# Group A's three-tap convolution: two of three channel chunks done by GpSimd in place of VectorE

**Profile.** One profiled execution on the slowest core, in us unless ns is written; L12 is line 12 of the kernel. 1 busy time (PEld: TensorE's weight loads), 2 busy tenths in 40 slices (PEclk: granted clock), 3 DMA queues, 4 the chain that ended last, 5 costly groups with the idle time before them and its releaser, 6 DMA issues.

```text
span 375.8 us, 7265 instructions; the slowest of 8 cores (369.5 to 375.8 us)
## 1 busy us (share of the span) xinstructions
PE 319.8 (85%) x2365; PEld 162.8 (43%) x2400; DVE 240.2 (64%) x466; ACT 163.0 (43%) x350; POOL 64.1 (17%) x124
## 2 busy tenths in 40 slices
PE   0497277978998999999997999999979999989992
PEld 0363036434457445445453444445534444444440
DVE  0632274267999673279999732589996621688974
ACT  3554024298232234498252334793242323961331
POOL 3215870001210111001200221003002101001021
PEclk9999859889999999999999999999999999999998
DMA  6999999999959559696500278993001559600014
GB/s 182 281 329 308 260 255 209 166 207 208 143 119 231 166 118 320 142 247 213 135 35 0 105 144 185 221 292 62 0 3 56 183 143 241 222 3 0 2 54 169
DMA packets 26484, 59.75 MB, mean 159 GB/s; under 512 B 3280, under 2 KB 12128, under 8 KB 26432
## 3 DMA queue, kind: packets, MB, share of 16 engines
q1 hardware_dynamic: 19728, 46.07, 41.0%
q0 software_dynamic: 5856, 12.52, 20.6%
q10 hardware_dynamic: 864, 0.69, 0.7%
HBM read 57.38 MB, written 12.34 MB: 186 GB/s over the span
## 4 chain that ended last, share of the span: by engine, by line
PE 46%; DVE 23%; issue 13%; DMA 9%; ACT 3%; POOL 2%; SPq 1%; DVEq 1%; ACTq 1%; POOLq 0%
PE pb L417 23%; PE pb L505 12%; DMA stg<-w_in 7%; PE pb L430 3%; DVE acc L1062 3%; DVE hT L983 2%; DVE sza L1067 2%; DMA ud<-ubuf 2%; DVE p L1023 2%; DVE cb L1050 2%; DVE acc L1058 1%; DVE u L1101 1%; PE pb L517 1%; DVE yy L1095 1%; DVE u L1107 1%
## 5 line engine op out<-in xcount | busy, mean ns | idle before, releaser
L417 PE MATMUL pb<-hT,win 128*128 128x512 bf16 (+1 forms) x788 | 179.3, 381 | 6.6 <-DVE win L989 4.0
L417 PEld LDWEIGHTS pb<-hT,win 128*128 128x128 bf16 x816 | 78.9, 100 | 96.0 <-issue 13.9
L505 PE MATMUL pb<-wout,u 128*128 128x512 bf16 x249 | 56.6, 379 | 6.6 <-DVE u L1071 3.5
L816 ACT ACTIVATE yq<-stg 128x1024 bf16<-128x1024 f32 x17 | 18.0, 1057 | 57.8 <-DVE stg L1124 57.8
L505 PEld LDWEIGHTS pb<-wout,u 128*128 128x128 bf16 x256 | 24.7, 98 | 36.5 <-issue 9.4
L785 ACT ACTIVATE p<-pb,nmx 128x256 bf16<-128x256 f32 x64 | 30.0, 509 | 3.3 <-DVE nmx L1014 3.3
L1014 DVE TENSOR_REDUCE nmx<-pb 128x2 f32<-128x512 f32 x32 | 20.6, 685 | 14.7 <-PE pb L441 14.6
L1124 DVE TENSOR_TENSOR stg<-stg,pb 128x512 f32<-128x512 f32 x34 | 22.9, 684 | 11.2 <-PE pb L505 10.6
L1115 DVE SCALAR_TENSOR_TENSOR stg<-stg,rs,gfin 128x1024 f32<-128x1024 f32 (+1 forms) x18 | 21.9, 1223 | 10.8 <-POOL rs L1347 10.8
L404 PE MATMUL pb<-idb,xh 128*128 128x128 bf16 x136 | 12.1, 240 | 19.2 <-DVE xh L963 19.2
L1344 POOL TENSOR_SCALAR rs<-ss 128x1 f32<-128x1 f32 x17 | 5.0, 296 | 123.6 <-ACT yq L816 123.6
(11 more groups left out here) (147 smaller groups left out, 395.7 us busy)
## 6 DMA issues: line engine op xcount, KB each, us to landing
stg<-xp SPq DMA_DIRECT2D x16, 512.0 KB, 12.9
yp<-stg SPq DMA_DIRECT2D x15, 512.0 KB, 2.8
xpr<-xp SPq DMA_DIRECT2D x14, 512.0 KB, 9.0
stg<-w_in SPq DMA_DIRECT2D x13, 512.0 KB, 13.7
u<-ud SPq DMA_DIRECT2D x27, 135.0 KB, 4.6
win<-w_in POOLq DMA_DIRECT2D x3, 1024.0 KB, 27.8
stg<-w_mem SPq DMA_DIRECT2D x4, 512.0 KB, 11.8
wout<-w_out POOLq DMA_DIRECT2D x1, 2048.0 KB, 49.9
```

Of the source, the lines that this page charges most:

```text
L417: i = pe.matmul(p[:, cols], lhsT=win[:, c, k, :], rhs=hT[b % 2][:, k, cols], start=(k == 0), stop=(k == 7))
L505: i = pe.matmul(banks[t, half][:], lhsT=o[:, k, t * 128:(t + 1) * 128], rhs=wout[:, k, half * 512:(half + 1) * 512], start=(k == 0), stop= ...
L816: act.activation(out=yq[2], in_=x_res((b, t))[0], func=AF.Square, accum_out=ss2[:, n % 4:n % 4 + 1]).then_inc(c_sq2, 1)
```

**Old kernel.**

- time, median of 3 executions: 378.15 us
- the profiled execution, its own time: 377.41 us
- its span on the slowest core (core 4): 375.8 us
- TensorE busy (matmuls): 319.8 us, 85% of the span
- VectorE busy: 240.2 us, 64%
- ScalarE busy: 163.0 us, 43%
- GpSimd busy: 64.1 us, 17%
- the chain that ended last: TensorE, VectorE: 46% and 23% of the span

**Reference program.**

```python
h = rmsnorm(x, g_norm)
bg_a, cg_a, v_a, z_a, a_b, g_b, z_b, q_x, z_x = split(h @ w_in)
conv_a, new_ctx_a = causal_dwconv(ctx_a, cg_a * v_a, w_conv_a, b_conv_a)   # 3 taps, per channel
out_a = bg_a * conv_a * silu(z_a)                                          # 384 channels
out_b = silu(layernorm(causal_dwconv31(a_b * sigmoid(g_b)))) * silu(z_b)   # 384 channels
out_x = cross_attn(q_x, k, v) * silu(z_x)                                  # 256 channels
y = rmsnorm(x + concat(out_a, out_b, out_x) @ w_out, g_final)
```

**Patch.** GpSimd takes the taps of chunks 0 and 1 in each of the four blocks. It has them as five instructions, since each of the last two taps is a multiplication into a scratch tile `tap` and an addition into `acc`. VectorE keeps the gate (`gate_a_out`) and the product (`out_a`), and the whole of chunk 2. GpSimd's place for chunk 0 is ahead of the layer norm's reciprocal square root, and for chunk 1 behind it. On VectorE `out_a(b, 1)` moves behind `ln_elem(b)`; a new semaphore `g_acc` tells VectorE that a chunk's taps are done.

```diff
@@ -212,6 +212,7 @@
         szb_s = pT_home[:, 0:384].rearrange("p (j w) -> p j w", w=128)
         yy_s = pT_home[:, 384:768].rearrange("p (j w) -> p j w", w=128)
         yq_s = pT_home[:, 768:1152].bitcast(BF16).rearrange("p (a j w) -> p a j w", a=2, j=3)
+        tap = ubuf[:].rearrange("p a b -> p (a b)")[:, 0:1024].bitcast(F32)
         cb_s = cb[:, 0:480].rearrange("p (j s w) -> p j s w", j=3, s=16)
         pb = [es.enter_context(nc.psum_tensor("pb%d" % i, [128, 512], F32)) for i in range(8)]
 
@@ -227,7 +228,7 @@
         v_maxs, v_pns, v_pts, v_om, v_outxs = sem("score_max_s"), sem("p_norm_s"), sem("p_turned_s"), sem("o_masked_s"), sem("out_x_s")
         g_rsn, g_lnr, g_lnrs, g_rs2 = sem("x_rsqrt"), sem("ln_rsqrt"), sem("ln_rsqrt_s"), sem("out_rsqrt")
         c_first = sem("act_first")
-        g_set, g_self, g_w4 = sem("pool_set"), sem("pool_self"), sem("conv_taps")
+        g_set, g_self, g_w4, g_acc = sem("pool_set"), sem("pool_self"), sem("conv_taps"), sem("conv_a_acc")
         d_idf, d_gfin, d_cst, d_sca, d_scb, d_wout, d_zero = (sem("dma_" + n) for n in ("ident", "gfin", "cst", "sca", "scb", "wout", "zero"))
         d_x = [sem("dma_x%d" % i) for i in range(4)]
         d_wa = [sem("dma_wa%d" % i) for i in range(3)]
@@ -993,6 +994,8 @@
                 j.then_inc(v_win, 1)
 
             def glu(b, j):
+                if b:
+                    on.wait_ge(g_acc, by2(b - 1, 1))
                 if b == 1:
                     on.wait_ge(d_uw0[j], 16)
                 elif b:
@@ -1044,6 +1047,8 @@
                 bv = cb[:, 0:514]
                 if b or j:
                     on.wait_ge(v_self, own[0])
+                if j:
+                    on.wait_ge(g_acc, by2(b, j - 1))
                 dve.tensor_copy(out=bv[:, 0:2], in_=cvh[:, j, :])
                 on.wait_ge(c_cg, by3(b, j))
                 on.wait_ge(*full("v", b, j))
@@ -1052,23 +1057,30 @@
                 dve.tensor_copy(out=cvh[:, j, :], in_=bv[:, 512:514]).then_inc(v_cgv, 1)
 
             def conv_a(b, j):
+
                 bv = cb[:, 0:514]
-                if b == 0 and j == 0:
-                    on.wait_ge(d_small[3], 16)
                 n = step(dve.tensor_scalar(out=acc[:], in0=bv[:, 0:512], scalar1=cst[:, C_WCA + 3 * j:C_WCA + 3 * j + 1],
                                            scalar2=cst[:, C_BCA + j:C_BCA + j + 1], op0=ALU.mult, op1=ALU.add))
                 for k in (1, 2):
                     on.wait_ge(v_self, n)
                     n = step(dve.scalar_tensor_tensor(out=acc[:], in0=bv[:, k:k + 512], scalar=cst[:, C_WCA + 3 * j + k:C_WCA + 3 * j + k + 1],
                                                       in1=acc[:], op0=ALU.mult, op1=ALU.add))
+                gate_a_out(b, j)
+                on.wait_ge(v_self, n)
+                out_a(b, j)
+
+            def gate_a_out(b, j):
+                z = sza[j % 2]
                 on.wait_ge(c_za, by3(b, j))
                 on.wait_ge(*full("bg", b, j))
-                z = sza[j % 2]
                 dve.tensor_tensor(out=z[:], in0=z[:], in1=bank_of("bg", b, j)[:], op=ALU.mult).then_inc(v_bgz, 1)
-                on.wait_ge(v_self, n)
+
+            def out_a(b, j):
                 on.wait_ge(v_bgz, by3(b, j))
+                if j < 2:
+                    on.wait_ge(g_acc, by2(b, j))
                 on.wait_ge(*full("conv", b, 2))
-                dve.tensor_tensor(out=outT[:, j, :], in0=acc[:], in1=z[:], op=ALU.mult).then_inc(v_outa, 1)
+                dve.tensor_tensor(out=outT[:, j, :], in0=acc[:], in1=sza[j % 2][:], op=ALU.mult).then_inc(v_outa, 1)
 
             def ln_var(st, done, sums):
 
@@ -1289,7 +1301,8 @@
                     mask_o_s(g0)
                 turned_p(b, 2)
                 norm_p(b, 3)
-                conv_a(b, 0)
+                gate_a_out(b, 0)
+                out_a(b, 0)
                 on.wait_ge(*full("lnst", b))
                 if b:
                     on.wait_ge(*full("lnm", b - 1))
@@ -1307,10 +1320,11 @@
                 for jx in range(2):
                     attn_out(b, jx)
                 conv_a_in(b, 1)
-                conv_a(b, 1)
                 if g0 is not None:
                     score_max_s(g0 + 1)
+                gate_a_out(b, 1)
                 ln_elem(b)
+                out_a(b, 1)
                 if nxt:
                     copy_h(*nxt[2])
                 if g0 is not None:
@@ -1360,6 +1374,39 @@
                 c = slice(C_WC4 + 32 * j, C_WC4 + 32 * j + 32)
                 pool.tensor_tensor(out=w4[:, 32 * j:32 * j + 32, :], in0=cst[:, C_E4:C_E4 + 32].unsqueeze(1).to_broadcast([128, 32, 32]),
                                    in1=cst[:, c].unsqueeze(2).to_broadcast([128, 32, 32]), op=ALU.mult).then_inc(g_w4, 1)
+
+            def conv_a(b, j):
+
+                bv = cb[:, 0:514]
+                on.wait_ge(v_cgv, by3(b, j))
+                on.wait_ge(d_cst, 16)
+                for i in range(2):
+
+                    on.wait_ge(*((d_uw[i], 16 * (b + 1)) if b else (d_uw0[i], 16)))
+                if b == 0 and j == 0:
+                    on.wait_ge(d_small[3], 16)
+                elif j == 0:
+                    on.wait_ge(v_outa, by3(b - 1, 2))
+                else:
+                    on.wait_ge(v_outa, by3(b, 0))
+                if b == 1 and j == 0:
+                    on.wait_ge(v_s, DVE_S["outa"])
+                pool.tensor_scalar(out=acc[:], in0=bv[:, 0:512], scalar1=cst[:, C_WCA + 3 * j:C_WCA + 3 * j + 1],
+                                   scalar2=cst[:, C_BCA + j:C_BCA + j + 1], op0=ALU.mult, op1=ALU.add).then_inc(g_self, 1)
+                own[0] += 1
+                on.wait_ge(g_self, own[0])
+                for k in (1, 2):
+
+                    pool.tensor_scalar(out=tap, in0=bv[:, k:k + 512], scalar1=cst[:, C_WCA + 3 * j + k:C_WCA + 3 * j + k + 1],
+                                       scalar2=None, op0=ALU.mult).then_inc(g_self, 1)
+                    own[0] += 1
+                    on.wait_ge(g_self, own[0])
+                    i = pool.tensor_tensor(out=acc[:], in0=acc[:], in1=tap, op=ALU.add)
+                    if k == 1:
+                        i.then_inc(g_self, 1)
+                        own[0] += 1
+                        on.wait_ge(g_self, own[0])
+                i.then_inc(g_acc, 1)
 
             def load_wa(i):
                 c = slice(13 + 4 * i, 17 + 4 * i)
@@ -1421,10 +1468,12 @@
                 if g0 is not None:
                     on.wait_ge(*full("s_pv", g0))
                     load_kv(g0 + 1, 1)
+                conv_a(b, 0)
                 on.wait_ge(v_lnvar, b + 1)
                 rsqrt(lnt[:, :, 2], lnt[:, :, 1], 1.0, 4, g_lnr)
                 if nxt:
                     rsqrt_x(*nxt[3])
+                conv_a(b, 1)
                 if b == 0:
                     on.wait_ge(*full("mkt", 1))
                     on.wait_ge(d_wout, 16)
```

**After the run.** The edit cost 4.3% of the run time.

The kernel with the change took 393.47 us (median of four executions, 391.78 to 395.76); the kernel before, timed beside it, 378.0 us. The ratio is 1.043, with a 95% interval of 1.040 to 1.047: the change costs 15 to 18 us. In some executions of these kernels the cores of one die run at a lower granted clock and take some per cent longer; the times and ratios here are those of the other executions. The profiled execution took 395.76 us. Its slowest core, core 1, has a span of 394.2 us, and the other seven lie between 385.3 and 389.4 us; core 1 has one wait more than they, 3.43 us for a transfer at 173 us. The median core went from 372.8 to 387.5 us, so the loss is on every core and not in this wait.

What follows compares the result with a forecast made beforehand. VectorE's program order was taken to bound each block, the first three each between 0.7 us gain and 0.7 us loss. 378.15 - 1 (last block) + 1 (GpSimd steps held up) gave 378.0 us, range 374.5 to 383.5.

Steps and rivals of the forecast that it cites:

- The bound: In each block VectorE's program order sets the time; the second block's closing projection matmuls idled 1.73 us for VectorE.
- What VectorE saves: Two sets of taps leave VectorE in each block, 2.2 us each, 17 us over four blocks.
- The 1 us that it added for GpSimd's steps held up beside VectorE: Over the whole kernel, GpSimd's steps are slowed while VectorE works beside them, adding 1 us to the forecast.
- The length of GpSimd's chain: GpSimd's five tap steps for a chunk take 4.4 to 5 us: addition 1.0, scaling 0.5 to 0.7, small gaps.
- The wait at the first chunk: VectorE's first product waits for GpSimd's taps, 1.2 to 1.8 us; layer norm, last attention tile and TensorE slip equally.
- The second chunk: Elementwise layer norm covers GpSimd's second set of taps; VectorE gains 2.2 us, part lost again waiting for shifted TensorE.
- The last block: In the fourth block GpSimd starts early and nothing waits; closing matmuls idled only 0.52 us, so about 1 us returns.
- The rival: Scalings cost like additions, GpSimd held up: five steps 7 us, 4 us lost per first chunk, 388 us; chance 0.14.

**Why the prediction was wrong.**

*The bound.* It said that VectorE's program order bounds each block. The new waits do come out of program order, on VectorE or on GpSimd. But little was to be gained by relieving VectorE: in the kernel with the third tap left out, where the long waits are gone, the wait at the last matmuls of the output projection fell only from 1.7 to 0.8 us in the second and the third block and the time by 0.6%.

*What VectorE saves.* It said 2.2 us a chunk, 17 us in all. The two groups of tap instructions fell by 16.3 us (24.5 to 8.2) and VectorE's busy time by 14.5 us, since its scalings of the attention tile took 2.9 us more beside GpSimd. This term was about right. The 1 us that it added for GpSimd's steps held up beside VectorE was enough: in the second block the five steps took 7.19 us at the first chunk, beside those scalings, and 7.09 us at the second.

*The length of GpSimd's chain: the step that failed.* It estimated the five steps at 4.4 to 5 us, from an addition of 1.0 us and a scaling of 0.5 to 0.7 us. They took 7.2 us: an addition 1.28, the first scaling 0.78, each of the other two 1.59 us. The addition was taken as half of one of 1024 elements, and took more than half of its 1.96 us. The estimate of the scalings came from a memset, which reads nothing, and made no difference between a scaling with one operation and one with two; this was the larger error, 0.9 to 1.1 us in each of two steps. The Trainium skill, GPSIMD Engine Reference, section "Elementwise — side-by-side cycle accounting", gives about 2.6 cycles an element for two inputs; at its 1.2 GHz that is an estimate of 1.1 us for 512 elements, and this trace's 1.28 us, 15% more, agrees roughly. The same page, section "Engine selection", calls one input "roughly line-rate"; the 1.59 us here are 3.1 ns an element and disagree, and the 0.71 us of the form with two operations, 1.4 ns an element, come nearer; the measurement decides.

This length is the main cause of the slowdown. With an operation that adds 0.0 put into the scalings, and nothing else changed, a scaling took 0.71 us, the chain 5.45 us and the kernel 382.6 us, 1.5% over the kernel before, where the full chain of 7.2 us gave 393.5 us, 4.3% over it. With the third tap left out, which computes less but keeps VectorE's work and all places, the chain took 4.1 us and the kernel 375.7 us, 0.6% less than the kernel before.

*The wait at the first chunk.* It said that VectorE would start the product 1.2 to 1.8 us late, with the last attention tile and TensorE behind it. The path was the right one and the size was not. VectorE waited 5.4 us for GpSimd, and TensorE was idle for 4.3 to 4.5 us where it had been for 0.6 to 0.8 us, in each of three blocks. In the second block that is 3.9 us later. The prediction's own sum gives this number once the chain has its measured length: 177.9 + 7.2 is 185.1 us, 3.9 us behind the 181.2 us at which the product had started. With this chunk alone on GpSimd the kernel took 390.3 us, 3.0% over the kernel before.

*The second chunk.* It said that the elementwise layer norm covers GpSimd's time. With a chain of 4.1 us (the third tap left out) it did, and with 7.2 us it doesn't: with this chunk alone on GpSimd, VectorE waited 8.8 us in four blocks for the product and the kernel took 384.1 us, 1.5% more than before.

*The last block.* It said that about 1 us comes back. The interval between the attention matmuls of the third and the last block stayed (80.3 to 80.4 us), although it holds the slow clock behind the third long wait, 1.5 to 2.8 us. The tail behind them grew from 34.2 to 35.5 us, and in it VectorE waited 1.9 us for the second chunk's product. With the third tap left out the interval is 78.4 us and the tail 33.8 us, so a gain is there once the chain is short.

*The rival.* It named scalings as long as additions, 7 us for the five steps, and 388 us. The length was nearly right (7.2 us), though it came from the scalings (1.59 us) being slower than the additions (1.28 us), and so was the 4 us lost at the first chunk (3.9 us). It got too little weight. The time came out 5 us higher. What no term of the prediction held is TensorE's clock, which fell behind the long waits: the matmuls behind each took 1.4 to 3.0 us longer, in three blocks. How the 5 us divide between this and the second chunk, which the rival did count in part, no run separates.

**What to carry to other kernels.**

Before work goes to another engine, compare the latency of its whole chain there with the slack at the place where its result is read. Here 3.4 us lay between the chain's earliest start (177.9 us in the second block) and the time at which the product had been read before (181.2 us), and the chain took 7.2 us; that the engine was busy for only 17% said nothing. When both engines run in program order, taking one wait away moves the delay to what stands next behind the chain, so shorten the chain first. Take the price of a step from a row with the same engine, the same number of inputs and the same operations, and leave room for the clock: each of the 4.5 us waits of TensorE here cost another 1.4 to 3.0 us in the matmuls behind it. If a slow step has another form that gives the same values, time it: the scaling with an operation more took less than half as long. Even so the change did not pay, since 5.45 us is still more than the slack.

**What the runs showed of the hardware.**

- GpSimd's scaling of 128x512 float32 by a column of scalars took 1.59 us with one operation and 0.71 us with a second one that adds 0.0. The first step, with the bias as second operand, took 0.78 us. Whether the tile is read from its first element or one or two further made no difference (1.59 us). Why the one-operation form is slower stays open.
- TensorE's granted clock averaged 0.75 over the 6 us behind an idle time of 4.50 us on one core. Counted over eight cores and three blocks, 24 places, by how long the 24 matmuls behind the wait took: behind 4.3 to 4.5 us they were 1.4 to 3.0 us longer in all 24 places, behind 2.5 to 2.8 us they were 1.4 to 1.7 us longer in 17 places, and behind 1.1 to 1.4 us in none.
- The idle time alone does not settle it. At the output projection of the second and third block, behind 1.7 us of idle time, 13 matmuls took 4.6 us in place of 3.0 in 3 of 16 places of the kernel before. In the kernel with the second chunk alone on GpSimd, which has a wait of 1.0 us more, 3.6 us of matmuls earlier, this was so in 5 of 16, always in the second block.
- VectorE's bfloat16 scalings from one SBUF tile to another took 0.87 us for four alone and 1.69 us beside a GpSimd step. One of its steps on 128x4 float32, with all operands in SBUF, took 0.18 us alone and 0.98 us on average beside GpSimd's addition of 128x512. Its instructions with an operand in PSUM kept their length to within 6 ns.
